# One kernel, five edits: earlier constants, a later memset wait, row maxima finished on GpSimd, projections as fillers, and the last group's squares on VectorE

### What is the reference?

```python
h = rms_norm(x, norm_mix_pre_g)
proj = h @ w_in                      # q, k, v of 8 MoBA heads; q1, q2, k1, k2, v of 4 differential heads; 2 gates
ya = moba_attention(...)             # block-sparse: own block of 256 keys and the top 3 earlier blocks, ALiBi
a = probs(q1, k1) - lam * probs(q2, k2)                  # softmax probabilities, causal, ALiBi
yb = rms_norm(a @ v, diff_subln_g, SUBLN_EPS) * 0.8
merged = sigmoid(ga) * (ya @ w_branch_a) + sigmoid(gb) * (yb @ w_branch_b)
x = x + rms_norm(merged @ w_out, norm_mix_post_g)
h = rms_norm(x, norm_ffn_pre_g)
x = x + rms_norm((silu(h @ w_gate) * (h @ w_up)) @ w_down, norm_ffn_post_g)
```

### Which lines change?

- SyncE loads the identity and the triangular mask right behind the first tile of rows, ahead of the gain (broadcast to 128 partitions) and of row tiles 1 to 4.
- TensorE's wait for VectorE's eight memsets moves from the head of each sequence to the two places that use what they set.
- VectorE keeps only the reduction of the row maxima. GpSimd makes the high part (0 - m) and the remainder (m + high); the remainder has the other sign now, and so has its row of constants. GpSimd follows ORDER during attention, with its weight loads in it.
- In the schedule, projections count as three units less urgent than other work that could start, and the q and k projections of group 1 are planned into the stage ahead of the attention of group 0 (-40 to 0), in place of 0.5 to 35.5.
- For the last head group, the squares and the final scaling are done by VectorE, with one scalar_tensor_tensor for each half; the logarithm and exponential stay on ScalarE.

```diff
--- before.py
+++ after.py
@@ -71,7 +71,7 @@
         qx[h, 12], qx[h, 13], qx[h, 14], qx[h, 15] = c1, c1, c2, c2
         kx[h, 8], kx[h, 9], kx[h, 10], kx[h, 11] = -c1, -c1, -c2, -c2
         kx[h, 12], kx[h, 13], kx[h, 14], kx[h, 15] = hi, lo, hi, lo
-        kx[h, 16:18] = 1.0
+        kx[h, 16], kx[h, 17] = 1.0, -1.0
         if h < 8:
             for n in range(8):
                 kx[h, n] = (pos // 256 == n).astype(np.float32)
@@ -148,7 +148,7 @@
             plan += [((3.3 if g <= 4 else 6.3), ("yt", g - 1, 3, 0, 0))]
     if s < 8:
         qk = [st for c in range(4) for kind in "qk" for st in proj(kind, s, c)]
-        plan += spread(qk, 0.5, 35.5)
+        plan += spread(qk, 0.5 if s > 1 else -40.0, 35.5 if s > 1 else 0.0)
         plan += spread([st for c in range(4) for st in proj("v", s, c)], 35.6, 69.0)
         plan += spread(guard(s, 0, range(8)), 36.0, 47.0) + spread(guard(s, 0, range(8, 16)), 47.0, 71.5)
         plan += [(48.0, ("nm", s, 0, 0, 0)), (49.6, ("mt", s, 0, 0, 0))]
@@ -298,13 +298,16 @@
             dur = 0.54 if what < 64 else 0.6 if what % 16 < 8 else 1.05
             done["fin", what] = self.after("dve", done["pv", CHUNK_END[what] - 1] + self.TO_PSUM, dur)
         elif kind == "fb":
-            done["fb", what] = self.after("act", done["fin", what], 1.57)
+            if what < 112:
+                done["fb", what] = self.after("act", done["fin", what], 1.57)
+            else:
+                done["fb", what] = self.after("act", self.after("dve", done["fin", what], 0.75), 0.65)
         elif kind == "fc":
-            done["fc", what] = self.after("pool", done["fb", what], 1.0)
+            done["fc", what] = self.after(*(("pool", done["fb", what], 1.0) if what < 112 else ("dve", done["fb", what], 0.69)))
         elif kind == "nt":
             self.pe += 0.5
         elif kind == "fill" and what[0] == "nm":
-            done[what] = self.after("dve", 0.0, 0.7)
+            done[what] = self.after("pool", self.after("dve", 0.0, 0.18), 0.6)
         elif kind == "fill":
             pk, g, a, b, pc = what
             key = pass_key(what)
@@ -367,7 +370,7 @@
         if t is not None:
             found.append((t, 0.0, "main"))
         now = [f for f in found if f[0] <= m.pe + 0.03]
-        name = min(now, key=lambda f: f[1])[2] if now else min(found)[2]
+        name = min(now, key=lambda f: f[1] + (3.0 if f[2] == "proj" else 0.0))[2] if now else min(found)[2]
         if name == "main":
             kind, what = main.pop(0)
             if kind == "pv":
...
+    zeros = ar.alloc("zeros", [128, 8], F32)
...
+    dSQ7 = ar.alloc("dSQ7", [128, 2, 128], BF16)
...
-    s_nm = sem("row_maxima")
+    s_rm = sem("row_maxima")
+    s_nm = sem("row_maxima_split")
@@ -690,7 +696,6 @@
 
         for seq in range(nseq):
             hT, yT = REG[seq % 2], REG[1 - seq % 2]
-            e.wait_ge(s_vv1, 8 * (seq + 1))
             for kind, what in ORDER:
                 if kind == "nt" and seq == 0:
                     norm_transposes(0, what, 3 + what % 2)
@@ -726,6 +731,7 @@
                         e.wait_ge(s_fin, chs - 1)
                     if what < 2:
                         e.wait_ge(s_trc, 16 * seq + 16)
+                        e.wait_ge(s_vv1, 8 * (seq + 1))
                     e.wait_ge(s_exp, us + 1)
                     begun = not u.first
                     for j, (col, q0, nq) in enumerate(u.parts):
@@ -802,7 +809,7 @@
                     elif pk == "yt":
                         ins = y_transposes(seq, g, a, bank)
                     else:
-                        e.wait_ge(s_nm, 3 * (2 * (16 * seq + 2 * g + a) + b + 1))
+                        e.wait_ge(s_nm, 2 * (2 * (16 * seq + 2 * g + a) + b + 1))
                         ins = e.transpose(out=ps[0:16, bank, :].bitcast(BF16)[:, 0:128], in_=nmax[a][:, b, :],
                                           identity=ident[:])
                     if last_part:
...
-        e.wait_ge(s_cset, 3)
+        e.wait_ge(s_cset, 4)
@@ -955,7 +962,7 @@
                     c = what % 8
                     f = 32 * seq + 8 * (what // 16 - 4) + c
                     e.wait_ge(s_fin, 128 * seq + what + 1)
-                    for t in range(2):
+                    for t in range(2 if what < 112 else 0):
                         e.activation(out=dSQ[:, t, :], in_=dY[:, 2 * c + t, :], func=AF.Square,
                                      accum_out=dSS[f % 2][:, t:t + 1]).then_inc(s_dq, 1)
                     e.wait_ge(s_dq, 2 * f + 2)
@@ -1051,6 +1058,7 @@
         e.memset(epsS[:], 1e-5).then_inc(s_cset, 1)
         e.memset(epsD[:], 1e-6).then_inc(s_cset, 1)
         e.memset(ln08[:], float(np.log(0.8))).then_inc(s_cset, 1)
+        e.memset(zeros[:], 0.0).then_inc(s_cset, 1)
 
         def norm_rows(seq, k):
             kk = 16 * seq + k
@@ -1149,16 +1157,30 @@
                                                op0=ALU.mult, op1=ALU.add).then_inc(s_fin, 1)
                 elif kind == "fill" and what[0] == "nm":
                     g, a, b = what[1], what[2], what[3]
-                    m = 2 * (16 * seq + 2 * g + a) + b
-                    rm = rmax[a][:, 8 * b:8 * b + 8]
                     emptied(e, seq, ("gr", g, a, 8 * b + 7, 2 * b + 1))
-                    e.tensor_reduce(out=rm, in_=pmax[a][:, 8 * b:8 * b + 8, :], axis=AX.X, op=ALU.max).then_inc(s_nm, 1)
-                    e.wait_ge(s_nm, 3 * m + 1)
-                    e.tensor_scalar(out=nmax[a][:, b, 0:8], in0=rm, scalar1=-1.0, scalar2=None,
-                                    op0=ALU.mult).then_inc(s_nm, 1)
-                    e.wait_ge(s_nm, 3 * m + 2)
-                    e.scalar_tensor_tensor(out=nmax[a][:, b, 8:16], in0=rm, scalar=-1.0, in1=nmax[a][:, b, 0:8],
-                                           op0=ALU.mult, op1=ALU.subtract).then_inc(s_nm, 1)
+                    e.tensor_reduce(out=rmax[a][:, 8 * b:8 * b + 8], in_=pmax[a][:, 8 * b:8 * b + 8, :], axis=AX.X,
+                                    op=ALU.max).then_inc(s_rm, 1)
+                elif kind == "fb" and what >= 112:
+                    c = what % 8
+                    f = 32 * seq + 24 + c
+                    e.wait_ge(s_fin, 128 * seq + what + 1)
+                    e.wait_ge(s_drs, 2 * f - 3)
+                    for t in range(2):
+                        e.scalar_tensor_tensor(out=dSQ7[:, t, :], in0=dY[:, 2 * c + t, :], scalar=1.0,
+                                               in1=dY[:, 2 * c + t, :], op0=ALU.mult, op1=ALU.mult,
+                                               accum_out=dSS[f % 2][:, t:t + 1]).then_inc(s_dq, 1)
+                elif kind == "fc" and what >= 112:
+                    c = what % 8
+                    f = 32 * seq + 24 + c
+                    if c == 0:
+                        made(e, seq, ("yt", 5, 3, 0, 0))
+                    e.wait_ge(s_dy, f)
+                    e.wait_ge(s_drs, 2 * f + 2)
+                    for t in range(2):
+                        ins = e.scalar_tensor_tensor(out=YG[1][:, 2 * c + t, :], in0=dY[:, 2 * c + t, :],
+                                                     scalar=dRS[f % 4][:, t:t + 1], in1=gsub[:],
+                                                     op0=ALU.mult, op1=ALU.mult)
+                    ins.then_inc(s_dy, 1)
                 elif kind == "fill" and what[0] in EMPTIED_BY_DVE:
                     pk, g, a, b, pc = what
                     n = PASS[pass_key(what)]
@@ -1263,42 +1285,53 @@
             e.dma_start(out=w[:, :, 0:256], in_=w_gate_r[:, :, 256 * fp:256 * fp + 256]).then_inc(s_wgu[fp % 2], 16)
             e.dma_start(out=w[:, :, 256:512], in_=w_up_r[:, :, 256 * fp:256 * fp + 256]).then_inc(s_wgu[fp % 2], 16)
 
-        def diff_outputs(seq, g):
-
-            made(e, seq, ("yt", g - 2, 3, 0, 0))
-            for c in range(8):
-                f = 32 * seq + 8 * (g - 4) + c
-                e.wait_ge(s_fin, 128 * seq + 16 * g + 8 + c + 1)
-                e.tensor_tensor(out=dYG[c % 2][:], in0=dY[:, 2 * c:2 * c + 2, :],
-                                in1=gsub[:].unsqueeze(1).to_broadcast([128, 2, 128]), op=ALU.mult).then_inc(s_dg, 1)
-                e.wait_ge(s_dg, f + 1)
-                e.wait_ge(s_drs, 2 * f + 2)
-                e.tensor_tensor(out=YG[g % 2][:, 2 * c:2 * c + 2, :], in0=dYG[c % 2][:],
-                                in1=dRS[f % 4][:].unsqueeze(2).to_broadcast([128, 2, 128]),
-                                op=ALU.mult).then_inc(s_dy, 1)
+        def diff_outputs(seq, g, c):
+
+            f = 32 * seq + 8 * (g - 4) + c
+            if c == 0:
+                made(e, seq, ("yt", g - 2, 3, 0, 0))
+            e.wait_ge(s_fin, 128 * seq + 16 * g + 8 + c + 1)
+            e.tensor_tensor(out=dYG[c % 2][:], in0=dY[:, 2 * c:2 * c + 2, :],
+                            in1=gsub[:].unsqueeze(1).to_broadcast([128, 2, 128]), op=ALU.mult).then_inc(s_dg, 1)
+            e.wait_ge(s_dg, 24 * seq + 8 * (g - 4) + c + 1)
+            e.wait_ge(s_drs, 2 * f + 2)
```

(54 more changed lines are left out.)

### What did one profiled run look like?

The page is one execution under the profiler, slowest core; times in us unless marked ns, Lnnn a source line. Parts: engine busy times, 40 slices in busy tenths (PEclk is TensorE's granted clock), DMA queues, the critical chain, the costliest instruction groups (busy, mean ns, idle before and its releaser), DMA issues.

```text
span 2807.5 us, 58411 instructions; the slowest of 8 cores (2785.8 to 2807.5 us)
## 1 busy us (share of the span) xinstructions
PE 2622.0 (93%) x19134; PEld 1492.3 (53%) x19360; DVE 1477.1 (53%) x2874; ACT 1406.7 (50%) x2910; POOL 276.1 (10%) x358
## 2 busy tenths in 40 slices
PE   3799999998899999999988999999989999999998
PEld 2366666777444444444444666777664444444443
DVE  4677777778234833233227777777743374222112
ACT  5367667777523854135124766777772264112111
POOL 0000011112210011001000001011121101100100
PEclk8699999999999999999998999999989999999998
DMA  7111041102332797456411114110034348854522
GB/s 163 12 13 28 11 40 17 18 6 32 57 38 39 239 162 120 113 113 109 89 54 13 32 18 40 18 18 6 2 50 61 34 165 174 115 103 97 76 45 83
DMA packets 229001, 184.09 MB, mean 66 GB/s; under 512 B 107818, under 2 KB 198444, under 8 KB 228716
## 3 DMA queue, kind: packets, MB, share of 16 engines
q0 software_dynamic: 199712, 87.05, 25.5%
q1 hardware_dynamic: 29004, 93.29, 10.6%
HBM read 233.52 MB, written 33.55 MB: 95 GB/s over the span
## 4 chain that ended last, share of the span: by engine, by line
PE 85%; DVE 4%; issue 4%; DMA 3%; ACT 3%; SPq 0%; DVEq 0%; ACTq 0%; POOL 0%; POOLq 0%
PE ps L881 21%; PE ps L894 11%; PE ps L797 9%; PE ps L710 8%; PE ps L826 8%; PE ps L759 8%; PE ps L734 6%; PE ps L843 4%; PE ps L766 4%; PE ps L855 2%; DVE pmax L1169 2%; PE ps L713 1%; PE ps L800 1%; DMA qk<-mrow 1%; DMA xin<-x 1%
## 5 line engine op out<-in xcount | busy, mean ns | idle before, releaser
L1169 DVE TENSOR_REDUCE pmax<-ps 128x1 f32<-128x512 f32 (+3 forms) x1280 | 739.6, 607 | 217.0 <-PE ps L797 138.5
L953 ACT ACTIVATE pbf<-ps 128x512 bf16<-128x512 f32 (+1 forms) x1152 | 617.5, 572 | 215.3 <-PE ps L710 152.5
L881 PE MATMUL ps<-reg,wgu 128*128 128x512 bf16 x2756 | 611.6, 380 | 3.8 <-DMA wgu<-w_up 0.6
L797 PE MATMUL ps<-qk,qk 80*128 80x512 bf16 (+3 forms) x1280 | 437.1, 359 | 37.8 <-DVE pmax L1169 18.0
L710 PE MATMUL ps<-qk,qk 82*128 82x256 bf16 (+1 forms) x2304 | 449.9, 272 | 11.4 <-DMA qk<-mrow 11.4
L881 PEld LDWEIGHTS ps<-reg,wgu 128*128 128x128 bf16 x2816 | 275.1, 98 | 329.6 <-issue 10.3
L734 PE MATMUL ps<-vv,pbf 128*128 128x65 bf16 (+1 forms) x4352 | 386.8, 209 | 21.2 <-ACT pbf L953 16.2
L734 PEld LDWEIGHTS ps<-vv,pbf 128*128 128x128 bf16 x4352 | 296.8, 99 | 84.2 <-issue 38.5
L1229 DVE TENSOR_TENSOR actT<-ps,sg 128x512 bf16<-128x512 f32 x176 | 121.8, 692 | 406.2 <-PE ps L881 391.7
L894 PE MATMUL ps<-Wd,actT 128*128 128x512 bf16 x1380 | 313.2, 388 | 6.5 <-DVE actT L1229 4.9
L759 PE MATMUL ps<-reg,wsl 128*128 128x512 bf16 x932 | 281.3, 395 | 25.6 <-DVE ind L1097 8.1
(11 more groups left out here) (104 smaller groups left out, 2470.2 us busy)
## 6 DMA issues: line engine op xcount, KB each, us to landing
xin<-x SPq DMA_DIRECT2D x58, 512.0 KB, 4.3
wgu<-w_gate POOLq DMA_DIRECT2D x44, 512.0 KB, 7.1
wgu<-w_up POOLq DMA_DIRECT2D x44, 512.0 KB, 9.0
x1s<-tst SPq DMA_DIRECT2D x32, 512.0 KB, 3.1
xin<-x1s SPq DMA_DIRECT2D x32, 512.0 KB, 4.8
y<-tst SPq DMA_DIRECT2D x32, 512.0 KB, 3.1
wsl<-w_in POOLq DMA_DIRECT2D x48, 256.0 KB, 6.5
Wd<-w_down POOLq DMA_DIRECT2D x22, 512.0 KB, 10.6
```

What stands on the lines that cost most here:

```text
L797: ins = e.matmul(ps[:, bank, 0:k1 - 512 * pc], lhsT=q[0:80, b * 128:(b + 1) * 128], rhs=kx[0:80, 512 * pc:k1], start=True, stop=not diagonal)
L881: ins = e.matmul(ps[:, b0 + up, :], lhsT=wg[:, kc, w0:w0 + 128], rhs=h2T[:, kc, cs], start=(kc == 0), stop=(kc == 7))
L953: e.activation(out=PBF[us % NPB][:, 0:w], in_=ps[:, us % 3, 0:w], func=AF.Exp).then_inc(s_exp, 1)
L1169: e.tensor_reduce(out=pmax[a][:, b, pc:pc + 1], in_=ps[:, bank, 0:nk], axis=AX.X, op=ALU.max).then_inc(s_edve, 1)
```

### What were the times without the change?

| | us |
|---|---|
| median of 3 runs | 2816.38 |
| lowest, highest | 2806.84, 2991.84 |
| the profiled execution, its own time | 2809.07 |
| its span on the slowest core (core 2), granted clock 0.967 | 2807.5 |
| spans of the 8 cores | 2785.8 to 2807.5 |

### What was expected?

TensorE, busy for 93% of the span, was taken to bound the kernel; 8 + 4.5 + 14 + 3 + 3 - 8 = 24.5 us gained, from 2809 to about 2784 us, range 2755 to 2812 us.

### What happened to the run time?

Run time went up by 0.77%.

The changed kernel took 2840.09 us (median of 6 runs, lowest 2828.4) against 2816.26 us before; the ratio of the undisturbed runs is 1.0077, with a 95% interval of 1.0043 to 1.0111. It is slower by about 0.8%, some 22 us, where 1% faster was forecast. The profiled execution took 2830.22 us, with a span of 2828.4 us on core 0.

A forecast was written before the change was run, and what follows sets the result against it.

The forecast's parts named there:

- 8 us at the first start: First sequence's start: the mask lands early, first transposes wait about 11 us for the first normalised tile; about 8 us kept.
- 4.5 us at the second: Second sequence's start: no 8.1 us wait for memsets, only for the last feed-forward output to leave its bank; 4.5 us gained.
- 14 us from projections moved into idle time: Both starts: group 1's 64 moved matmuls fill TensorE's holes and lighten the group behind; 7 us per sequence gained.
- 3 us from the squares: Last head group: squares on VectorE remove a cause of TensorE's 16.2 us wait for exponentials; 3 us gained.
- 3 us from relieving VectorE: Steady stages: taking work off VectorE is worth little, 3 us gained.
- 8 us for GpSimd: After v of group 3: negate and split queue behind weight loads, TensorE stands about 4 us per sequence; 8 us lost.
- a way to the other side: Every maxima transpose: reordered fillers and GpSimd's slower hand-over stall TensorE 64 times by over 1 us; about 2830 us.
- the reordered fillers: Maxima transposes: the changed filler order, with GpSimd's slower hand-over, stalls TensorE; no size of its own, about 2830 us together.

### Why was the prediction wrong?

The prediction said 2784 us, 1% faster: gains of 8 us at the first start, 4.5 us at the second, 14 us from projections moved into idle time, 3 us from the squares and 3 us from relieving VectorE, less 8 us for GpSimd. The kernel became 0.8% slower, some 22 us. The steps that failed are the charge of 8 us for GpSimd, which was far too small and left out one of two waits; the 14 us for projections, of which nothing shows; and the lower urgency of projections, which it did not price.

In what follows, a stage is the time from the first exponential of one head group to that of the next, and its lengths are medians of the 8 cores; the split is the pair of small instructions that divide the row maxima in two bf16 parts; the moved loads are GpSimd's weight loads that fall due when v of a group is done, taken to the middle of the next stage. Ratios are to the time of the kernel before.

**The main cause, which it undersized: where GpSimd's weight loads stand against the row maxima.** It named half of the mechanism, maxima queued behind load issues, and charged 4 us for each sequence, at one place. Against the kernel before, the changed one lost 8.3 us in the two stages of group 3, 9.3 us in those of group 7 and 5.0 us at the starts, the three places where loads now meet the maxima. Moving those loads to the middle of a stage, and nothing else, took the kernel from 1.0077 to 0.9966, 1.1% or about 31 us. Two separate waits made this up. First, the split itself: GpSimd works in order, and eleven load issues held it for 9.1 us at group 3 (351.55 to 360.67 us in the trace; estimated at 9.5), three at each start for some 2.6 us; TensorE waited 18.3 us for the split instead of 3.5, in four stops. Second, the transfer, which the prediction did not count: the transposed maxima go back into q by a DMA of 2 KB, which took 1.70 us alone, 6.66 us with 2 MB of feed-forward weights in flight and 9.68 us amid the eleven loads, where TensorE stood for 4.49 us more behind its 5.31 us for the split. The wait for the rows of maxima rose from 11.7 to 16.3 us. In the last group GpSimd, which now follows the schedule, issued these loads 1.9 us before the stage's first exponential (671.47 and 673.4 us on core 0); before the change it did so 5.7 us after it, behind all outputs of group 6 (673.58 and 667.9 us). So the small write now started amid the transfer. The Trainium skill, DMA: Bandwidth & Descriptors, section "SWDGE vs HWDGE vs iDMA", says that DMAs generated in software and in hardware feed different queues inside each DMA engine, and that the engine goes round robin between them. The trace, with the loads in a software queue and SyncE's writes in a hardware queue, does not contradict it but shows that another queue is no shield: SyncE's write took about four times as long beside GpSimd's loads.

That it is both waits and not one was learned from a miss. With the loads put right behind the split, TensorE's wait for the split fell to 1.7 us, but its wait for the rows rose from 16.3 to 33.2 us and the kernel ran at 1.0115. With the split back on VectorE and the loads left in place, TensorE waited 1.8 us for the split, but 7.17 us in one stop at group 3 for the rows, and the kernel stayed at 1.0075. With the loads some ten units further on, both waits nearly vanished, at 1.7 and 5.1 us. The prediction's price counted TensorE's stop alone; in group 3 the granted clock was 0.92 to 0.96 with the stops and 1.00 on every core without them, worth a further 3.2 us of longer matmuls in the median of the cores and 4.9 us on the slowest.

The prediction had named a way to the other side, with about 2830 us: a slower hand-over by GpSimd that stops TensorE by over 1 us at each of 64 transposes of maxima, together with the reordered fillers. Its time came close to the measured one, but not for that reason: TensorE stopped for the split at 4 of the 64, for 3.9 to 5.3 us, each time behind loads.

**What it did not price: the lower urgency of projections.** Beyond "the reordered fillers" in its rival, the prediction has no term for the 3.0 by which projections became less urgent. Taken out alone it gave 1.0010 instead of 1.0077, and taken out beside the moved loads 0.9915 instead of 0.9966: 14 to 19 us, with intervals that leave some width to this. In the three differential stages, where TensorE has about 75 us of work in 80, the lower urgency cost 1.3 to 1.8 us each on average, 9.3 us in all. Those stages' extra time was idle TensorE (4.6 us against 2.6 in that of group 6, at the same work and the same full clock), and over the whole span its waits for VectorE's maxima of scores were 27.4 us against 21.0, and for the sums dY 10.9 against 4.9. The reading that fits is that, when guards go ahead of projections whenever both can start, the products that VectorE must reduce come closer together, and projections no longer lie between them. The waits are shown; the spacing was not measured by itself. Another part is shown: the lower urgency let v of group 3 finish two units ahead of the next split where it had been five with equal urgency, and with that the wait for the split was 18.3 us against 11.6. So the two causes overlap.

**The projections moved ahead: the count was wrong.** It took all 64 matmuls of group 1's q and k as moved into idle time and counted 14 us. By the built schedule, 12 of the 32 parts (of two matmuls) stand before the first weighted sum, and 5 stood there before; the other 20 stand in one block between the eighth and the ninth sum. It is the same 12 with equal urgency, so the 3.0 is not what held the rest back; what did stays open. The stage of group 0 became 3.4 and 2.3 us shorter, but not because a hole was filled: TensorE was idle in it for 7.9 and 8.1 us, where it had been 6.2 and 6.7 us, and the granted clock was 0.89 and 0.87 instead of 0.86. Start and stage of group 0 together became 3.7 us shorter in the first sequence and 3.0 us longer in the second, where the forecast's terms for them come to 15 and 11.5 us less.

**The first start: right in kind, and spent before attention.** The first transposes no longer wait for the mask. They waited 13.1 us for the first normalised tile (estimated at 11), and then the weights of group 0 landed only at 27.0 us and set the next step. The projections of the fourth column began 83.4 us into the span instead of 89.0 (cores 0 and 2), 5.6 us ahead, and 4.3 us ahead by the medians of the cores, where 8 were forecast. From there to the first exponential it then took 22.3 us instead of 18.0 (medians), so that the two kernels are level (106.1 and 106.4 us). With the moved loads this stretch took 20.0 us, and with the moved loads and equal urgency 18.0 us, the same 12 parts ahead of the first sum each time. That points to the late split and the lower urgency, and not to the moved projections, as what took the lead back; since the first exponential spreads over some 7 us from core to core in either kernel, it is no more than a pointer.

**The memsets: right in kind.** TensorE waited 8.1 us for them and now waits 5.2 us for the last output to leave its bank; 2.9 us, not 4.5.

**The squares: no gain and no loss.** With them put back the kernel ran at 1.0074, against 1.0077. TensorE's waits for exponentials did fall, from 16.3 to 11.5 us (medians of the cores), but they stayed at 11.9 us with the squares put back, so it was not the squares that shortened them.

**Relief of VectorE: too small at 3 us.** With the two small operations back on VectorE, the three stages of groups 4 to 6 together grew by 4.0 us in the first and 5.3 us in the second sequence. Handing them to GpSimd was a good trade; its queue spoiled it.

With the two costly parts repaired, loads in mid-stage and equal urgency, the rest of the change ran at 0.9915 (0.9888 to 0.9942), about 24 us faster. That this is the forecast's size is luck, since its terms did not come about as counted. And part of it is not the change's own: the moved loads also made the stages of group 3 4.7 and 5.7 us shorter than in the kernel before, which already lost time to them there.

### What carries over to other kernels?

Before a short step of a critical chain is moved to an engine that looks idle, list what else that engine issues just ahead of it: 10% busy did not keep this one from being late by up to 5.3 us. Place bulk loads by the small transfers they meet, not only by when their data are needed: issued ahead of the split and right behind it, the same loads cost 1.1% and 1.5% more than in mid-stage. And when a schedule's weights change, count in the built order what really moved, and check the stages that had no holes to fill.

### What did the runs show of the hardware that was not expected?

A span on GpSimd's row of a weight load is the time to issue it, not to move it. Each load takes 0.78 to 0.96 us there, while the six early loads of 256 KB took a median of 14.9 us from issue to landing beside the first rows of x. The Trainium skill, Perfetto Trace Analysis, section "DMA Instruction — SWDGE (GPSIMD)", says the same, that the profiler's end marks the last descriptor written. The trace agrees: at group 3 GpSimd began the split at 360.67 us, when the last of the eleven loads was issued, and the small write behind the loads ended only at 372.5 us. GpSimd is free for the next instruction long before the DMA engines are free for the next transfer: two moments, and both held up the maxima here.

The granted clock behind the start differs from core to core in steps, for the same program. In the stretch of 92 us that holds group 0 of the changed kernel (PE, PEld, DVE, ACT, POOL busy us; clock, DMA share, GB/s), cores 0, 1 and 2:

```profile
106.00:198.00 92.00, 84.03 (x730) 53.23 (x732) 67.85 (x145) 46.58 (x89) 1.61 (x8) 0.81 0.01 2
...
106.00:198.00 92.00, 85.41 (x667) 54.03 (x664) 63.40 (x134) 43.21 (x80) 1.60 (x8) 0.72 0.01 2
...
106.00:198.00 92.00, 83.84 (x781) 53.09 (x781) 71.91 (x152) 49.88 (x95) 1.61 (x8) 0.89 0.01 2
```

Six cores ran the stage at 0.89 in 89.8 to 90.1 us; the core at 0.81 in this stretch took 96.3 us for its stage, and the one at 0.72 took 102.2 us. TensorE was about as busy on all three, so the steps come from the clock. It changes between full speed (1.00, 2.4 GHz) and half of it (0.50, 1.2 GHz); from 140 to 160 us core 1 ran at 0.50 throughout, while core 0 had 0.65 and core 2 0.86. The falls come after a start in which TensorE was idle for about half of the time. Since the metric is the slowest core, such a step on one core can hide a gain of 6 us there, so differences of a few us between kernels in the stage of group 0 are not read as causes. Larger ones may have a cause in the kernel: with the moved loads all eight cores ran the first of these stages at 0.75 or 0.79, in 99.0 us or more, where six of eight had 0.89 in the changed kernel, and that took back part of what the moved loads gave. Why the clock differs, between cores and between kernels, was not settled.
